# Fifth tile's tokens prepared a layer earlier, late sums dealt by step, final norm per tile

**Profiler page.** The page is one execution under the profiler, slowest core; times in us unless marked ns, Lnnn a source line. Parts: engine busy times, 40 slices in busy tenths (PEclk is TensorE's granted clock), DMA queues, the critical chain, the costliest instruction groups (busy, mean ns, idle before and its releaser), DMA issues. The chain is left out here.

```text
span 3963.4 us, 36791 instructions
## 1 busy us (share of the span) xinstructions
PE 3440.3 (87%) x9512; PEld 1678.9 (42%) x9512; DVE 2693.8 (68%) x6302; ACT 1638.8 (41%) x4790; POOL 1452.8 (37%) x1321
## 2 busy tenths in 40 slices
PE   8888888888988989999999889888888888888886
PEld 4433433334444444455554474343333333333332
DVE  5767667768988977555554477547767777767765
ACT  3124444444555544533333305414444444444443
POOL 0024344444444444444443200024444444444342
PEclk9999999999999999999999898999999999999999
DMA  7379999999999999999999850149999999999997
GB/s 304 138 302 419 420 420 411 420 420 396 415 403 393 417 419 418 408 420 419 419 418 420 352 205 0 75 197 420 419 420 415 417 416 414 403 420 417 414 409 324
DMA packets 202627, 1462.16 MB, mean 369 GB/s; under 512 B 23088, under 2 KB 23472, under 8 KB 27056
## 3 DMA queue, kind: packets, MB, share of 16 engines
q0 software_dynamic: 189648, 1375.82, 84.4%
q1 hardware_dynamic: 12768, 84.00, 5.3%
HBM read 1457.63 MB, written 2.10 MB: 368 GB/s over the span
## 5 line engine op out<-in xcount | busy, mean ns | idle before, releaser
L1289 PE MATMUL ps<-arena 128*128 128x512 f32 x5120 | 2423.9, 613 | 423.3 <-ACT arena L1330 420.4
L1436 POOL DMA_INDIRECT arena<-experts,arena x1280 | 1432.9, 1119 | 2061.4 <-PE ps L1289 1787.8
L1361 DVE CUSTOM_DVE_ANT_0 arena<-arena 128x1024 f32<-128x1024 f32 x1280 | 1559.6, 1225 | 872.0 <-DMA arena<-experts,arena 862.9
L1289 PEld LDWEIGHTS ps<-arena 128*128 128x128 f32 x5120 | 929.2, 192 | 1739.7 <-ACT arena L1330 871.2
L1322 ACT ACTIVATE arena<-arena 128x1 f32<-128x1 f32 x1280 | 258.2, 202 | 1556.4 <-DVE arena L1361 1546.4
L1330 ACT ACTIVATE arena<-arena 128x128 f32<-128x128 f32 x1280 | 513.9, 402 | 94.3 <-issue 4.4
L1326 ACT ACTIVATE arena<-arena 128x1 f32<-128x1 f32 x1280 | 377.0, 295 | 89.9 <-issue 2.4
L1112 PE MATMUL ps<-arena 128*128 128x256 f32 x1280 | 289.5, 379 | 1.1 <-ACT arena L1258 1.1
L1112 PEld LDWEIGHTS ps<-arena 128*128 128x128 f32 x1280 | 242.0, 190 | 61.4 <-issue 31.1
L662 PE MATMUL ps<-arena 128*128 128x256 f32 x1024 | 239.2, 389 | 4.1 <-ACT arena L644 4.1
L662 PEld LDWEIGHTS ps<-arena 128*128 128x128 f32 x1024 | 200.6, 197 | 55.7 <-issue 25.3
(11 more groups left out here) (172 smaller groups left out, 2008.0 us busy)
## 6 DMA issues: line engine op xcount, KB each, us to landing
arena<-diff_w_in SPq DMA_DIRECT2D x24, 1024.0 KB, 9.0
arena<-experts,arena POOLq DMA_INDIRECT x1280
arena<-w_mod SPq DMA_DIRECT2D x16, 1024.0 KB, 4.9
arena<-w_late POOLq DMA_DIRECT2D x16, 1024.0 KB, 5.5
arena<-peer_wq SPq DMA_DIRECT2D x12, 1024.0 KB, 8.3
arena<-w_mod SPq DMA_DIRECT2D x4, 2048.0 KB, 17.9
arena<-w_early SPq DMA_DIRECT2D x8, 1024.0 KB, 9.3
arena<-b_mod POOLq DMA_DIRECT2D x12, 512.0 KB, 10.1
```

The costliest lines, as they stand in the source:

```text
L1289: last = nc.tensor.matmul(acc(t)[:, half * 512:(half + 1) * 512], diag[:, n % DIAGS, :], ring[:, n % SLOTS, D + half * 512:D + (half + 1) ...
L1361: nc.vector.tensor_tensor_reduce(out=u_row, in0=u_row, in1=h_of(t), scale=1.0, scalar=0.0, op0=ALU.mult, op1=ALU.add, accum_out=dots[:, j: ...
L1436: nc.gpsimd.indirect_dma_start(out=ring[:, n % SLOTS, :], out_offset=None, in_=experts, in_offset=bass.IndirectOffsetOnAxis(ap=idx_sb[:, u ...
```

**Old kernel.**

| what | value |
|---|---|
| time, median of 3 runs | 3962.28 us (3957.52 to 3963.97) |
| the profiled execution's own time / its span | 3965.18 us / 3963.4 us |
| PE, DVE, ACT, POOL busy | 87%, 68%, 41%, 37% |
| DMA, mean over the span | 369 GB/s, 1462.16 MB |
| end of layer 0's last addition on DVE | 2249.63 us |
| first QKV product of layer 1 | 2262.84 us |
| first score product of the attention | 2376.96 us |
| last expert's dot product in layer 1 ends | 3942.26 us |
| last addition to X (DVE) | 3946.77 to 3947.99 us |
| first square of the final norm / last norm product ends | 3948.35 / 3960.03 us |

**Task.**

```python
def rmsnorm(x, g):
    return x * rsqrt(mean(x * x, -1) + EPS) * g

# in every layer i; ctx only as keys and values in the last one
mod = silu(c) @ w_mod[i] + b_mod[i]
sh1, sc1, ga1, sh2, sc2, ga2 = split(mod, 6)
h = rmsnorm(x, norm_g[i, 0]) * (1 + sc1) + sh1
q, k, v = split(h @ w_in, 3)        # layer 1: w_in is 1024 x 3072
x = x + ga1 * mixer(q, k, v)        # q and k of latent tokens are rotated
h = rmsnorm(x, norm_g[i, 1]) * (1 + sc2) + sh2
x = x + ga2 * peer_ffn(h)           # sum over 128 gathered experts per token
...
return rmsnorm(x, final_g)
```

**Change tried.** Latent tile 2 is finished in unit 40 of layer 0. In unit 44 it is now normed and transposed beside the gathers (`LATER`), and the weights of column block 2 are fetched as a 15th load behind step 40. The 24 steps left begin with tile 2 on the column blocks 0 to 2, then tile 3 on the same three, whose norm and transposition run behind the first two steps; the rest goes as before in pairs. The late sums are no longer dealt as two half chunks behind step 2 to 17 but as 64 single sums spread over steps 2 to 23, behind each rotation instead of ahead of it, and the second late load waits for two steps. Attention's weight loads are issued ahead of the two small ones. The final norm is done per tile inside layer 1 and stored from there, and its block is gone.

```diff
@@ -69,7 +69,9 @@
...
 A_HT_AT = 32488
-A_HT2_AT = 34536
+A_HT2_AT = 5120
+A_W2_AT = 34536
+A_XN3_AT = 48872
 A_ROW_AT = 34536
...
@@ -101,6 +103,7 @@
...
 RING_AT = 36584
+LAST_G_AT = 9216
 PERS_AT = 52968
...
@@ -160,15 +163,6 @@
...
-    def square_sums(tiles, junk, signal):
-        for t in range(tiles):
-            nc.scalar.activation(junk, X[:, t, :], ACT.Square, accum_out=ssq[:, t:t + 1])
-            nc.scalar.drain()
-        nc.scalar.activation(rstd[:, 0:tiles], ssq[:, 0:tiles], ACT.Sqrt, scale=1.0 / D, bias=eps
-                             ).then_inc(sem(signal), 1)
     def late_streams(i):
...
@@ -209,6 +203,8 @@
...
             wait(eng, n + "used", q - 1)
+            if i == 1 and q == 1:
+                eng.wait_ge(sem("p_mm"), N_FIRST + 2)
             eng.dma_start(at((F_LATE_W_AT if i == 0 else LATE_W1_AT) + 2048 * (q % 2), 2048),
...
@@ -236,6 +232,31 @@
...
             last.then_inc(sem(n + "sum"), 1)
+    def late_share(s):
+        return 64 * max(0, min(s - 1, 22)) // 22
+    def late_ready(j):
+        return min(s for s in range(len(STEPS)) if late_share(s) >= 8 * (j + 1))
+    def late_steps(dve, s):
+        for n in range(late_share(s - 1), late_share(s)):
+            j, k, q = n // KD, n % KD, n // 4
+            w, a, c = late_weights(1, q)[:, k % 4, :], late_acc(1, j, 0), silu_c[:, k, 0:1]
+            if k % 4 == 0:
+                dve.wait_ge(sem(f"m1_late_w{q % 2}"), 16 * (q // 2 + 1))
+            if k == 0:
+                wait(dve, "m1_late_spread", j - 1)
+                last = nc.vector.tensor_scalar(a, w, c, None, ALU.mult)
+            else:
+                last = nc.vector.scalar_tensor_tensor(out=a, in0=w, scalar=c, in1=a, op0=ALU.mult, op1=ALU.add)
+            if k % 4 == 3:
+                last.then_inc(sem("m1_late_used"), 1)
+            last = dve.drain()
+            if k == KD - 1:
+                last.then_inc(sem("m1_late_sum"), 1)
...
@@ -540,10 +561,11 @@
...
     STEPS = ([(c, t) for c in range(12) for t in (FIRST[2:] if c < 4 else FIRST)]
-             + [(c, t) for c in range(12) for t in ORDER[4:]])
+             + [(0, 2), (1, 2), (2, 2), (0, 3), (1, 3), (2, 3)] + [(c, t) for c in range(3, 12) for t in ORDER[4:]])
     N_FIRST = 40
...
     SIDE = 31
+    LATER = 44
...
@@ -552,13 +574,13 @@
...
     def a_ring_weights(c):
-        return at(RING_AT + 2048 * ((c - 2) % 6), 2048)
+        return at(RING_AT + 2048 * ((c - 3) % 6), 2048)
...
     def a_tokens(t):
-        return at(A_HT_AT + D * FIRST.index(t) if t in FIRST else A_HT2_AT + D * (t - 2), KD, P)
+        return at(A_HT_AT + D * FIRST.index(t) if t in FIRST else A_XN2_AT if t == 2 else A_HT2_AT, KD, P)
...
@@ -578,7 +600,11 @@
...
             sp.dma_start(m_weights(c), w_early1[c]).then_inc(sem(f"m1_w{c}"), 16)
-        for load in range(14):
+        for load in range(15):
+            if load == 14:
+                sp.wait_ge(sem("p_mm"), N_FIRST)
+                sp.dma_start(at(A_W2_AT, 2048), diff_w_in[2]).then_inc(sem("a_w2"), 16)
+                continue
             if load < 2:
...
@@ -647,14 +673,17 @@
...
         c, t = STEPS[i]
-        if i == 0 or i == N_FIRST:
-            pe.wait_ge(sem("a_tr_out"), 4 if i == 0 else 6)
+        if i in (0, N_FIRST, N_FIRST + 3):
+            pe.wait_ge(sem("a_tr_out"), {0: 4, N_FIRST: 5, N_FIRST + 3: 6}[i])
         if i < N_FIRST or c < 2:
...
             w = a_weights(load)
+        elif c == 2:
+            pe.wait_ge(sem("a_w2"), 16)
+            w = at(A_W2_AT, 2048)
         else:
-            pe.wait_ge(sem(f"a_rw{c % 2}"), 16 * (c // 2))
+            pe.wait_ge(sem(f"a_rw{c % 2}"), 16 * ((c - 1) // 2))
             w = a_ring_weights(c)
...
@@ -726,6 +755,9 @@
...
             token_turn(pe, i, xn_first, xn_ps)
+        if u == LATER and j == 10:
+            pe.wait_ge(sem("p_turn_out"), turned(N_FIRST))
+            token_turn(pe, 4, xn_first, xn_ps)
         if u >= SIDE + 3 and j in PLACES_PE:
...
@@ -746,6 +778,12 @@
...
             token_out(act, i, FIRST[i], xn_ps)
+        if u == LATER and b == 2:
+            act.wait_ge(sem("e0_x_out"), 5)
+            token_square(act, 2, xn_first)
+            token_roots(act, 2, 3)
+        if u == LATER and b == 6:
+            token_out(act, 4, 2, xn_ps)
         if u >= SIDE + 3 and b in PLACES:
...
@@ -762,6 +800,11 @@
...
             token_scale(dve, FIRST[i], xn_first)
+        if u == LATER and b == 4:
+            dve.wait_ge(sem("a_rms"), 2)
+            nc.vector.reciprocal(rstd[:, 2:3], rstd[:, 2:3])
+            dve.drain()
+            token_scale(dve, 2, xn_first)
         if u >= SIDE + 3 and b in PLACES:
...
@@ -781,11 +824,8 @@
...
-    def xn_last(t):
-        return at(A_XN2_AT + D * (t - 2), D)
-    def xn_last_ps(t):
-        return PS[:, 2 * t * 512:2 * t * 512 + D]
+    xn_last = at(A_XN3_AT, D)
+    xn_last_ps = PS[:, 6 * 512:6 * 512 + D]
...
@@ -818,28 +858,29 @@
...
     def attention_sp(sp):
+        for c in range(3, 12):
+            if c >= 5:
+                sp.wait_ge(sem(f"a_rw{c % 2}"), 16 * ((c - 3) // 2))
+            if c >= 9:
+                sp.wait_ge(sem("p_mm"), N_FIRST + 2 * (c - 5))
+            sp.dma_start(a_ring_weights(c), diff_w_in[c]).then_inc(sem(f"a_rw{c % 2}"), 16)
         sp.dma_start(lam_in, diff_lam.to_broadcast([P, 256])).then_inc(sem("lam_in"), 16)
         sp.dma_start(subg, diff_g.rearrange("a p -> p a")).then_inc(sem("lam_in"), 16)
-        for c in range(2, 12):
-            if c >= 4:
-                sp.wait_ge(sem(f"a_rw{c % 2}"), 16 * (c // 2 - 1))
-            if c >= 8:
-                sp.wait_ge(sem("p_mm"), N_FIRST + 2 * (c - 5))
-            sp.dma_start(a_ring_weights(c), diff_w_in[c]).then_inc(sem(f"a_rw{c % 2}"), 16)
         sp.dma_start(at(A_WO2_AT, 2 * D), diff_w_out[:, 6 * D:8 * D]).then_inc(sem("wo_in"), 16)
...
     def attention_pe(pe):
-        for t in (2, 3):
-            token_turn(pe, t + 2, xn_last(t), xn_last_ps(t))
         for i in range(N_FIRST, len(STEPS)):
             step_product(pe, i)
+            if i == N_FIRST + 1:
+                token_turn(pe, 5, xn_last, xn_last_ps)
             if i > N_FIRST and STEPS[i - 1][0] < 8:
                 step_turn(pe, i - 1)
-            j = (i - N_FIRST - 4) // 2
-            if i % 2 == 0 and 0 <= j < LATE:
-                late_spread(pe, 1, j)
+            for j in range(LATE):
+                if late_ready(j) + 1 == i - N_FIRST:
+                    late_spread(pe, 1, j)
+        late_spread(pe, 1, LATE - 1)
...
@@ -919,12 +960,11 @@
...
     def attention_act(act):
-        for t in (2, 3):
-            token_square(act, t, xn_last(t))
-        token_roots(act, 2, LT)
-        for t in (2, 3):
-            token_out(act, t + 2, t, xn_last_ps(t))
+        token_square(act, 3, xn_last)
+        token_roots(act, 3, LT)
         for i in range(N_FIRST, len(STEPS)):
+            if i == N_FIRST + 1:
+                token_out(act, 5, 3, xn_last_ps)
             if STEPS[i][0] < 8:
...
@@ -965,18 +1005,18 @@
...
         nc.vector.memset(late_ones(1), 1.0)
-        dve.wait_ge(sem("a_rms"), 2)
-        nc.vector.reciprocal(rstd[:, 2:LT], rstd[:, 2:LT])
+        dve.wait_ge(sem("a_rms"), 3)
+        nc.vector.reciprocal(rstd[:, 3:LT], rstd[:, 3:LT])
         dve.drain()
-        for t in (2, 3):
-            token_scale(dve, t, xn_last(t))
+        token_scale(dve, 3, xn_last)
         for i in range(N_FIRST, len(STEPS)):
             s = i - N_FIRST
-            if 2 <= s < 2 + 2 * LATE:
-                late_sum(dve, 1, s - 2)
-            if s % 2 and 0 <= (s - 5) // 2 < LATE:
-                late_out(dve, 1, (s - 5) // 2)
             step_rotate(dve, i)
+            late_steps(dve, s)
+            for j in range(LATE):
+                if late_ready(j) + 1 == s:
+                    late_out(dve, 1, j)
+        late_out(dve, 1, LATE - 1)
...
@@ -1265,6 +1305,26 @@
...
+        def y_of(t):
+            return at((4096, 5120, 7168, 11264)[t], D)
+        def last_act(act, t):
+            W(act, "x_out", t + 1)
+            nc.scalar.activation(y_of(t), X[:, t, :], ACT.Square, accum_out=ssq[:, t:t + 1])
+            act.drain()
+            nc.scalar.activation(rstd[:, t:t + 1], ssq[:, t:t + 1], ACT.Sqrt, scale=1.0 / D, bias=eps
+                                 ).then_inc(sem("l_rms"), 1)
+        def last_dve(dve, t):
+            if t == 0:
+                dve.wait_ge(sem("final_g_in"), 16)
+            dve.wait_ge(sem("l_rms"), t + 1)
+            nc.vector.reciprocal(rstd[:, t:t + 1], rstd[:, t:t + 1])
+            dve.drain()
+            nc.vector.scalar_tensor_tensor(out=y_of(t), in0=X[:, t, :], scalar=rstd[:, t:t + 1], in1=at(LAST_G_AT, D),
+                                           op0=ALU.mult, op1=ALU.mult).then_inc(sem("l_done"), 1)
...
@@ -1343,6 +1403,8 @@
...
                     gate_exp(act, chosen[1])
+                if layer and u // 8 > 0 and u % 8 == 1 and b == 0:
+                    last_act(act, u // 8 - 1)
```

(33 more changed lines are left out.)

**Outcome.** Run time stayed within half a per cent, down by 0.18%.

| what | before | after |
|---|---|---|
| time, median of 17 runs each | 3963.97 us (3957.52 to 3970.65) | 3957.63 us (3946.12 to 3963.09) |
| ratio, 95% interval | | 0.9982 (0.9975 to 0.9989) |
| profiled execution's time / span | 3965.18 / 3963.4 us | 3954.79 / 3952.9 us |
| DMA | 369 GB/s, 1462.16 MB | 370 GB/s, 1462.16 MB |

What follows compares the result with a forecast made beforehand. Gathers were taken to bound both PEER layers late, TensorE and VectorE in turn between them. Terms 12 + 8 + 7 - 7.5 gave nearly 20 us saved, from 3962.3 to 3943 us, range 3933 to 3954 eight times in ten.

Steps and rivals of the forecast that it cites:

- Front: At layer 1's opening, the first QKV product starts near 2250 us on tile 2, tile 3's norm hidden: about 12 us saved.
- Even dealing of the sums: In the steps before attention, sums spread evenly over rotating and copying steps take 99 plus 5 us, against 114: 10 saved.
- the 2 us for late loads: In the steps before attention, 2 us taken off the 10 saved, for late loads or tables that come late.
- End: Final norm after layer 1: for one tile alone a square, a root and one product are left; 7 us saved.
- Extra transfers in stretches bound by DMA: Layer 0's tail: 1 MB of weights, 2.5 us; layer 1: three stores and the gain, 2 MB, 5 us; 7.5 lost.
- strongest way to end slower: Norms beside gathers cost 5 us in each of four units, late loads starve VectorE: about 3970 us; slower 0.04.
- Late loads that starve VectorE: Half of the slower case, in the steps before attention: only the front's 12 us of the saving is left there.
- new norms beside the gathers: Half of the slower case: roots on ScalarE and stores hold up ring places, 5 us in each of four units.

**Why the prediction was wrong.**

The direction was right, the size was not: 19 us were forecast, 6.3 came. The main cause is that the late loads, the sixteen of 1 MB that feed VectorE's sums between the 24 steps at layer 1's opening, came late: VectorE waited 14.0 us for them, where 2 us had been allowed. Point by point:

- **Front, 12 us saved by starting on the tile that is ready.** The first QKV product follows the end of layer 0 by 0.6 us instead of 13.2: 12.6 saved, as forecast.
- **Even dealing of the sums, 10 us saved, less 2 for late loads.** This step failed. The 24 steps were to take about 104 us plus the 2; they took 118.3, against 114.1 before. The sum of the work was sound: with only two of the sixteen late loads made, and all computation kept, the steps took 105.9 us and the kernel 3947.0 us. The term that was mis-sized is the 2 us for late loads: VectorE waited 14.0 us for them, against 2.4 before.
- **End, 7 us saved.** 7.9 measured: 7.5 us from the last addition to the end, 15.4 before.
- **Extra transfers in stretches bound by DMA, 7.5 us lost.** Layer 0 ended 2.9 us later (2.5 forecast) and layer 1's gathers to the last addition took 4.4 us longer (5 forecast). The kernel before has one trace, so each of the two may be off by run to run. Over the traces of the changed kernel and its six variants, layer 0 ended between 2249.9 and 2254.7 us, so its 2.9 us are not clear of that scatter; layer 1's gathers to the last addition took 1332.9 to 1334.3 us in all seven, against 1328.5 before.

Most of the missed 12 us come from the two places for late loads. A load is asked for only when the one two before it has been summed, and takes 5.1 us to land at best, 12.8 at worst. Before, 13.2 us passed at the opening, in which both tiles were normed; by 2254.2 us the first two late loads and the bias tables had been asked for, and much of what stands at the head of the steps was under way ahead of the first product (last two columns: DMA share, GB/s):

```profile
2249.63:2262.84 13.21, 3.63 (x16) 3.28 (x16) 1.75 (x4) 9.56 (x22) 3.75 (x7) 0.71 0.84 326
```

That is 4.3 MB. The change takes that time away, so these transfers run beside the first steps, and it keeps the loop between sum and load. With the early start but the old dealing of the sums, the steps grew from 114.1 to 126.2 us with 17.9 us of waits for late loads, so the front's saving was given back nearly in full, and the kernel took 3966.3 us, a ratio of 1.0002 to the one before. The even dealing then recovered 8 of these. With a third place, so that a load is asked for one half chunk sooner, and nothing left out, the waits fell from 14.0 to 4.6 us, the steps from 118.3 to 107.2, and the time to 3950.0 us, a ratio of 0.9960 where the change had 0.9982.

The 4.6 us that stayed are the wait for the third load, the longest in the changed kernel too (6.5 us). The DMA was full from its issue to its landing, at 415 GB/s with two places and 410 with three, as weight blocks, bias tables and late loads all come near the opening. With three places it was still issued only 10.6 us behind the first product, as the second load's added wait for two steps stands ahead of it; whether its wait would go without that, no run shows. Rivals were tried and gave nothing: without the added wait of the second load the steps took 117.6 us, with weight blocks held back 117.5, with two small loads moved ahead 118.2.

The page "Trainium Kernel Development and Optimization" of the Trainium skill, section Best Practices, says "Double-buffer for performance". These runs agree that overlap is what counts, and show that two places were not enough for it here: the steps took 118.3 us with two, 107.2 with three. "DMA: Bandwidth & Descriptors" of the Trainium skill, section Queues, rings and completion order, states that each DMA engine takes turns between the queues it has work for. No run here shows the turns themselves; what the runs show is that reordering the transfers moved the waits and did not end them. The longest wait for a late load went from 6.5 to 7.5 us, or fell to 4.4 while one 35 us behind it grew to 6.0, and the sum stayed between 13.5 and 14.9.

The forecast's strongest way to end slower had two halves. Late loads that starve VectorE are what happened in part. The other half, new norms beside the gathers that hold up ring places for 5 us in each of four units, did not come at that size: layer 1's gathers took 4.4 us longer in all. How these 4.4 us divide between the norms, the stores and the gain's load, no run separates.

Two things were not in the forecast at all. The first is TensorE's clock. Over the steps TensorE was busy 103.0 us in the changed kernel, and 96.5 with three places, where its granted clock was 1.00 in five windows in place of 0.86 to 0.98 (below). The kernel before had 103.0 us too, so the change did not bring this cost; in the trace with three places it is gone. The second is the attention behind the steps. It took 241.1 us after the change and 242.5 before, while the six variants of the changed kernel took 242.1 to 246.6 in a stage that none of them changes. These times follow the granted clock in the attention's first 80 us: 241.1 and 242.1 us at 0.83, 242.5 and 243.3 at 0.81, 245.0 to 246.6 at 0.76 or 0.77. With three places it was 0.77 and 245.6 us, so in the traces 4.5 of the 11.1 us won in the steps were lost again there. What sets the clock in the attention was not tried. The spans of the two traces differ by 10.5 us, more than the 6.3 us between the medians. That is luck of single executions: the one after lies 2.8 us under its kernel's median, the one before 1.2 us above its own.

**What to carry to other kernels.**

Idle time at the head of a stage may be the time in which its first loads are under way: before taking it away, list what moves in it and what asks for each load. Where a loop of two places ties a load to the use of the one two before it, compare the landing time, its longest too, with the work between that use and the need. Here dealing the work out more evenly gained 7.9 us of the steps and still left 14.0 us of waits; one more place took 9.4 of them.

**What the runs showed of the hardware.**

The granted clock of TensorE fell after stalls of VectorE that left TensorE idle, though not after each and not only there. Windows over the 24 steps, with two places for late loads and with three (the third from last column is the granted clock, as a share of 2.4 GHz; then DMA share and GB/s):

```profile
2253.11:2277.00 23.89, 23.89 (x111) 20.72 (x112) 12.36 (x40) 6.81 (x16) 4.25 (x8) 0.93 0.97 376
2277.00:2301.00 24.00, 19.16 (x78) 15.17 (x77) 14.83 (x38) 1.49 (x4) 1.58 (x3) 0.86 0.79 298
2301.00:2325.00 24.00, 18.07 (x81) 14.34 (x80) 17.53 (x46) 1.86 (x5) 2.12 (x4) 0.95 0.74 276
2325.00:2349.00 24.00, 23.35 (x97) 19.14 (x97) 17.29 (x35) 2.40 (x4) 1.58 (x3) 0.90 0.49 161
2349.00:2371.40 22.40, 18.57 (x79) 14.55 (x77) 16.20 (x27) 0.00 (x0) 1.58 (x3) 0.98 0.45 157
```

```profile
2250.57:2272.00 21.43, 21.43 (x107) 18.91 (x108) 11.70 (x39) 6.85 (x16) 4.77 (x9) 1.00 0.98 385
2272.00:2294.00 22.00, 17.55 (x78) 13.64 (x78) 15.01 (x38) 1.49 (x4) 1.58 (x3) 1.00 0.89 346
2294.00:2316.00 22.00, 20.08 (x94) 16.39 (x93) 19.44 (x48) 1.86 (x5) 2.12 (x4) 1.00 0.84 310
2316.00:2338.00 22.00, 21.34 (x98) 17.82 (x97) 17.37 (x36) 2.40 (x4) 2.11 (x4) 1.00 0.70 247
2338.00:2357.80 19.80, 16.05 (x71) 12.71 (x69) 14.91 (x24) 0.00 (x0) 0.53 (x1) 1.00 0.27 101
```

With two places some products run at the clock's lower level (1.2 GHz) for part of their time. One follows TensorE's idle time of 4.18 us behind the third load, and takes 5.69 us instead of 3.62. Another follows the stall behind the eighth load:

```profile
2321.18 0.44 PE L700 MATMUL ps<-arena 128*128 128x128 f32 x2 [3.65 <-DVE arena L740]
...
2323.72 2.07 PE L266 MATMUL ps<-arena 128*128 128x512 f32 x2 [2.10 <-DVEq L257]
...
2325.59 5.62 PE L691 MATMUL ps<-arena 128*128 128x256 f32 x16
```

The first two products were slow as well, 8.83 us where three places had 7.14, before any wait for a late load; with only two late loads made, and no such wait at all, they took 8.82. And with three places a wait of 4.6 us left the clock at 1.00. What decides in these cases stays open.

Also, a late load can be late while the DMA is not full: while the eighth load was under way the DMA moved 303 GB/s, against 418 late in layer 0, and the load still took 8.7 us to land, where the quickest took 5.1.
